# Three plain leading FFN chunks per layer instead of four, in a two-layer fp32 encoder step

### Which function is being tuned?

```python
def swiglu(x, g, w_gu, w_down):
    gu = rmsnorm(x, g) @ w_gu
    return (jax.nn.silu(gu[..., :D_FF]) * gu[..., D_FF:]) @ w_down

# in trunk(), for each layer:
    x = x + jnp.concatenate([op, om], axis=-1) @ w_out[i]   # pooling or forgetting attention, and memory attention
    x = x + swiglu(x, g_ffn[i], w_gu[i], w_down[i])
```

### Which lines change?

The leads go from four chunks to three, so chunk 3 of each layer becomes a pair, the first one. The table `prepare` is packed into three chunks; the first block set of hidden chunks (0 and 1) is no longer mixed during the leads but in the second pair, the next one (2 and 3) in the third; the set of chunks 4 and 5 stays with the pair behind chunk 5, now the fourth. Pairs from the fourth on (`late`) sum their right up block on VectorE, the first three by a DMA that accumulates. In the attentions ScalarE's two copies of turned probabilities come ahead of its two exponentials. The first layer's sum of squares of x becomes two matmuls over all rows in place of six narrower ones in four row blocks; VectorE zeroes the unused corner for it.

```diff
-    LEADS = 4
+    LEADS = 3
...
             for e in range(2):
+                if turned:
+                    add("turn_probs", r=turned.rows[e], first=turned.first and e == 0, g=before["g"])
+            for e in range(2):
                 if new:
                     add("exp", r=new.rows[e])
-                if turned:
-                    add("turn_probs", r=turned.rows[e], first=turned.first and e == 0, g=before["g"])
...
         prepare = {(0, 0): [("scale", 2), ("scale", 3), ("scale", 4), ("scale", 5)],
                    (0, 1): [("scale", 6), ("scale", 7), ("mix", 2), ("mix", 1), ("hi", 0)],
-                   (1, 0): [("mix", 3), ("mix", 6), ("hi", 1), ("hi", 2)],
-                   (1, 1): [("lo", 0), ("lo", 1), ("hi", 3), ("hi", 4)],
-                   (2, 0): [("lo", 2), ("lo", 3), ("blocks", k0), ("hi", 5), ("hi", 6)],
-                   (2, 1): [("lo", 4), ("lo", 5), ("pair", count["pair"]), ("blocks_hi", k0)],
-                   (3, 0): [("lo", 6), ("blocks_lo", k0)], (3, 1): []}
+                   (1, 0): [("mix", 3), ("mix", 6), ("hi", 1), ("hi", 2), ("lo", 0)],
+                   (1, 1): [("lo", 1), ("lo", 2), ("hi", 3), ("hi", 4)],
+                   (2, 0): [("lo", 3), ("lo", 4), ("hi", 5), ("hi", 6)],
+                   (2, 1): [("pair", count["pair"]), ("lo", 5), ("lo", 6)]}
...
-            if n == 1:
-                k = k0 + LEADS // 2 - 1
+            if n in (1, 2):
+                k = k0 + n - 1
             elif made and made.j % 2 and made.j < PLAIN0:
                 k = k0 + made.j // 2
...
                     v.tensor_scalar(ACC[0:LS, L:T], IDENT[0:LS, 0:LS], TSS[0:LS, MK + TT:MK + NT], None, ALU.mult).then_inc(x_diagonal, 1)
+                    v.memset(ACC[LS:P, L:T], 0.0).then_inc(x_diagonal, 1)
...
                 if s.m == marks["r"].m:
 
-                    pe.wait_ge(x_diagonal, 2)
-                    ones = ONES[:].bitcast(F32)
-                    for k, (lo, hi) in enumerate(halves(T)):
-                        for t0 in range(0, T, P):
-                            rows = min(P, T - t0)
-                            c0_, c1_ = max(lo, t0), min(hi, t0 + rows)
-                            if c0_ < c1_:
-                                last = t.matmul(MISC[:, s.m % 2, k, c0_ - lo:c1_ - lo], ones[0:rows], ACC[0:rows, c0_:c1_],
-                                                start=True, stop=True)
-                    last.then_inc(misc_done, 1)
-                    return
-                pe.wait_ge(sq_free, s.s)
+                    pe.wait_ge(x_diagonal, 3)
+                else:
+                    pe.wait_ge(sq_free, s.s)
                 sums(s.m, ONES[:].bitcast(F32), ACC, T)
```

More of the change, by code:

```diff
@@ L318, in feed_forward @@
                     add("prepare_" + what, layer=layer, k=k)
+        last_lead = next(s for s in reversed(steps) if s.kind == "lead")
         order, waiting = [], []
@@ L351, in feed_forward @@
                 h=layer * FC + j if which == "gu" else None, prev=prev, nxt=n + 1 < len(order),
-                alone=n == 0, bank=n % 2, side=count["acc"] % 2, before=steps[-1] if n == 0 else None,
+                alone=n == 0, bank=n % 2, side=count["acc"] % 2, before=last_lead if n == 0 else None,
                 m=count["job"], g=count["acc"], made=made, k=k,
@@ L1378, in _ @@
                     a.activation(BH[:, s.k], BT[:, s.k], ACT.Copy).then_inc(xc_hi, 1)
-                elif s.kind == "prepare_blocks_hi":
-                    blocks_hi(s.k)
                 elif s.kind == "pair":
@@ L1795, in _ @@
                     v.tensor_tensor(BL[:, s.k], BT[:, s.k], BH[:, s.k], ALU.subtract).then_inc(xc_lo, 1)
[L1796 to L1799, removed]
                 elif s.kind == "prepare_pair":
```

### What does the profiler show before the change?

The page is one execution under the profiler, slowest core; times in us unless marked ns, Lnnn a source line. Parts: engine busy times, 40 slices in busy tenths (PEclk is TensorE's granted clock), DMA queues, the critical chain, the costliest instruction groups (busy, mean ns, idle before and its releaser), DMA issues.

```text
span 1218.1 us, 23223 instructions
## 1 busy us (share of the span) xinstructions
PE 1209.8 (99%) x9044; PEld 1168.6 (96%) x9044; DVE 979.4 (80%) x1600; ACT 650.5 (53%) x1176; POOL 79.9 (7%) x110
## 2 busy tenths in 40 slices
PE   9999999999999999999999999999999999999998
PEld 8998999999999999999989986899999999999998
DVE  5777458999999999976776477557999999999973
ACT  6667335454555555555764367534455555455543
POOL 2000000001001001102001100000001000100200
PEclk9999999999999999999999999999999999999999
DMA  7343222236325433525344210023235423532623
GB/s 247 105 139 106 69 72 86 75 88 137 102 87 118 114 96 96 142 77 169 123 139 132 86 53 2 25 81 87 70 76 137 119 81 104 133 102 78 137 80 104
DMA packets 201484, 124.08 MB, mean 102 GB/s; under 512 B 6419, under 2 KB 194163, under 8 KB 201120
## 3 DMA queue, kind: packets, MB, share of 16 engines
q1 hardware_dynamic: 190048, 103.30, 28.8%
q0 software_dynamic: 11136, 19.23, 7.2%
q10 hardware_dynamic: 192, 0.06, 0.0%
HBM read 106.67 MB, written 7.94 MB: 94 GB/s over the span
## 4 chain that ended last, share of the span: by engine, by line
PE 96%; DVE 1%; ACT 1%; DMA 1%; issue 1%; SPq 0%; ACTq 0%; DVEq 0%
PE ACCP L1875 32%; PE ACCP L1896 25%; PE MISC L1896 23%; PE ACCP L2039 3%; PE ACCP L2199 3%; PE ACCP L2170 2%; PE MISC L1912 1%; PE MISC L2141 1%; PE MISC L2154 1%; DMA XR<-in_x_prompt 1%; PE MISC L2158 1%; PE ACCP L1935 1%; PE MISC L1918 1%; PE ACCP L1949 1%; PE ACCP L1886 0%
## 5 line engine op out<-in xcount | busy, mean ns | idle before, releaser
L1106 ACT ACTIVATE WH<-RAW 128x1024 fp32r<-128x1024 f32 (+2 forms) x149 | 144.3, 968 | 142.3 <-PE ACCP L1875 120.2
L1124 ACT ACTIVATE EH<-SB 128x1024 fp32r<-128x1024 f32 (+1 forms) x116 | 112.6, 971 | 158.8 <-DVE SB L1468 74.7
L1443 DVE TENSOR_TENSOR WL<-RAW,WH 128x1024 fp32r<-128x1024 f32 (+2 forms) x148 | 166.2, 1123 | 18.0 <-ACT WH L1106 16.9
L1474 DVE TENSOR_TENSOR EL<-SB,EH 128x1024 fp32r<-128x1024 f32 (+1 forms) x116 | 128.7, 1109 | 5.3 <-ACT EH L1124 3.2
L1896 PE MATMUL MISC<-BH,EH 128*128 128x288 f32 x360 | 106.7, 296 | 0.0
L1896 PE MATMUL ACCP<-BH,EH 128*128 128x288 f32 x360 | 106.6, 296 | 0.0
L1896 PE MATMUL MISC<-BL,EH 128*128 128x288 f32 x360 | 106.2, 295 | 0.0
L1896 PE MATMUL ACCP<-BL,EH 128*128 128x288 f32 x360 | 106.2, 295 | 0.0
L1896 PE MATMUL MISC<-BH,EL 128*128 128x288 f32 x360 | 105.9, 294 | 0.0
L1896 PE MATMUL ACCP<-BH,EL 128*128 128x288 f32 x360 | 105.8, 294 | 0.0
L1875 PE MATMUL ACCP<-XH,WH 128*128 128x288 f32 x480 | 104.1, 298 | 0.0
(11 more groups left out here) (380 smaller groups left out, 3439.0 us busy)
## 6 DMA issues: line engine op xcount, KB each, us to landing
RAW<-in_w_gu SPq DMA_DIRECT2D x88, 512.0 KB, 4.2
RAW<-in_w_down SPq DMA_DIRECT2D x48, 384.0 KB, 3.8
RAW<-in_w_in SPq DMA_DIRECT2D x16, 512.0 KB, 4.7
RAW<-in_w_mem_kv SPq DMA_DIRECT2D x16, 512.0 KB, 3.8
RAW<-in_w_out SPq DMA_DIRECT2D x16, 512.0 KB, 3.8
X<-PC POOLq DMA_DIRECT2D x48, 144.0 KB, 2.8
RAW<-in_w_down SPq DMA_DIRECT2D x16, 256.0 KB, 2.8
RAW<-in_w_kv SPq DMA_DIRECT2D x8, 512.0 KB, 3.8
```

What stands on the lines that cost most here:

```text
L1106: a.activation(panel_in(WH, w % SPLIT_SLOTS, p), panel_in(RAW, p % RAW_SLOTS, p), ACT.Copy).then_inc(split_ready(w, True)[0], 1)
L1124: a.activation(EH[:, first:first + n, 0:nh], mixtures(s)[:, first:first + n, 0:nh], ACT.Copy).then_inc(block_hi, n)
L1443: v.tensor_tensor(panel_in(WL, w % SPLIT_SLOTS, p), panel_in(RAW, p % RAW_SLOTS, p), panel_in(WH, w % SPLIT_SLOTS, p), ALU.subtract).then_ ...
L1474: v.tensor_tensor(EL[:, first:first + n, 0:nh], mixtures(s)[:, first:first + n, 0:nh], EH[:, first:first + n, 0:nh], ALU.subtract).then_in ...
```

### How long did it take before?

| | |
|---|---|
| median of 3 runs | 1219.89 us (1219.04 to 1220.08) |
| the profiled execution's own time | 1219.84 us |
| its span in the trace | 1218.1 us |
| TensorE busy | 1209.8 us (99%), 9044 matmuls |
| VectorE busy | 979.4 us (80%) |
| ScalarE busy | 650.5 us (53%) |
| mean DMA rate | 102 GB/s |
| chain that ended last | PE 96%, DVE 1%, ACT 1%, DMA 1%, issue 1% |
| TensorE's granted clock | 9 tenths or more in every slice |

### What did the forecast say?

TensorE was taken to bound the kernel nearly everywhere, with VectorE running beside it without a gap where the change acts. Terms -3.2 - 0.5 + 5.2 + 3.4 gave +4.9 us: 1224.8 us predicted, range 1221.5 to 1227.8.

### What happened to the run time?

Run time stayed within half a per cent, up by 0.5%.

The changed kernel takes 1225.3 us (1224.2 to 1228.5) against 1219.9 us: a ratio of 1.005, 95% interval 1.003 to 1.007. The profiled execution took 1224.24 us, its span is 1222.5 us (before: 1218.1).

The account below looks back on a forecast made before the run.

Parts of the forecast that it names:

- the ledger: Whole kernel: saved TensorE work and x's shorter sum against VectorE delays, -3.2 - 0.5 + 5.2 + 3.4 = +4.9 us.
- 3.2 us of saved matmuls: One chunk per layer: two plain panels, 2 x 6.39 us, become an 11.20 us pair; 1.58 us less TensorE work per layer.
- a wait of 2.6 us per layer in the first pair: First pair's second block needs a half-weight remainder at 870.8; VectorE starts that 0.7 us remainder only after 872.7.
- some 1.7 us before the first down pair: Three pairs with block sets in a row, VectorE falling back 1.5 us each: first down pair about 1.7 us later per layer.
- two separate costs: FFNs of both layers: first-pair stall and first-down-pair delay entered the sum as separate terms, +5.2 and +3.4 us.
- the side parts: x's sum and the attentions: one sum for x's blocks gains 0.5 us; the new order of copies and exponentials gains nothing.
- The one sum: Sum for x's blocks: 0.97 us instead of 1.48, another 0.5 us off the path.
- The copies ahead of the exponentials: Both attentions: the new order gains nothing, since TensorE has work throughout.
- the FFNs' loss: FFNs of both layers: VectorE delays of 5.2 and 3.4 us against 3.2 us of saved TensorE work.

### Why was the prediction right, and where its steps were off?

**The main cause.** Turning one plain chunk per layer into a seven-block pair took work from TensorE and gave more to VectorE, in a stretch where VectorE was idle for only 1.8 us of 53. Between the take of the third lead chunk's gate panel (the changed kernel's last lead chunk) and the first down pair, TensorE's work fell by 12 matmuls, 1.58 us, VectorE's busy time rose from 51.54 to 54.28 us, and the stretch grew from 53.32 to 55.99 us in the second layer and to 56.13 in the first. With 0.5 us per layer just behind it the two FFNs became 6.4 us longer. With some 4 us of VectorE work per layer left out behind the first pair and the same work on TensorE, the traced span fell from 1222.5 to 1217.3 us, both at full clock. With only the other two parts of the change, and four lead chunks as before, the kernel took 1217.8 us, 1.3 less than before; the conversion is the whole loss.

**Right: the ledger and the direction.** The prediction set 3.2 us of saved matmuls against a wait of 2.6 us per layer in the first pair and some 1.7 us before the first down pair, and forecast 1224.8 us (1225.3 measured). The wait in the first pair measured 2.78 us. It was read in advance from the kernel before by adding up what VectorE has to do, in its list's order, from the gate panel's end to the remainder that TensorE needs: take, split, two remainders, four mixtures, two remainders, half a remainder. The later waits came to 1.4 us more per layer at their places in the fourth pair and the first down pair. For the two FFNs the sum was +5.4 us, and 6.4 was measured; some of the difference sits in TensorE's busy time, which fell by 1.07 us in the stretch and not by 1.58.

**Wrong: two separate costs.** The prediction added the two delays as if each had its own remedy. With the last two input remainders made later, the wait in the first pair fell from 2.78 to 0.24 us, and the time stayed: 1224.5 us, and 55.97 us instead of 55.99 in the stretch. Most of the wait came back, up to half a microsecond at a time, in the next three pairs. Both delays are one cost, VectorE's total work in the stretch. That the sum came out right all the same is, by argument and not by a run, because the two were computed one after the other along the same timeline, so that together they measured the total.

**Partly open: how far less VectorE work would go.** With some 4 us of VectorE work per layer left out (remainders of the first two block sets) and two remainders of the input made later as well, the stretch shortened by 3.0 us in the second layer, not by 4: VectorE then waited 0.44 us in two pairs for ScalarE's copies, and in the first layer once 1.26 us for a weight panel. The time was 1219.8 us where I had expected 1215.5, and at full clock no better than with the work left out alone (1219.0 us). So VectorE's work sets the stretch in the changed kernel, but with less of it ScalarE's copies and the order of the list come next; which of them counts most was not separated. What a full kernel with less VectorE work would take was not tried.

**Too small: the side parts.** The one sum was put at 0.5 us; by the trace the sum fell from 1.48 to 0.97 us, and the stretch with the product around it by 0.7. The copies ahead of the exponentials were given nothing, because TensorE seemed to have work throughout the attentions; the second layer's attention fell from 74.95 to 74.04 us. TensorE's busy time there fell with it (74.04 to 73.03 us) though the work is the same: a busy share of 99% did not mean that TensorE's own work set the time, and "busy" was read as "bound". The first layer's attention did not change.

**Missed: the clock.** In the prediction a wait costs its own length. In the changed kernel a wait of 2.8 us often costs more: in one traced execution matmuls behind it ran at half the pace (0.24 us apart instead of 0.13) for 3.3 us, which put the first down pair off by 1.3 us in the first layer and 1.5 in the second. The changed kernel's eight executions lay between 1224.2 and 1228.7 us, and six of them had a mean granted clock of 0.995 to 0.998; with 20 matmuls that nobody reads put into that wait all four had 1.000 and lay between 1224.0 and 1225.1. At full clock, then, the change costs 4.4 us in the pair of traces, and 5.4 and 5.7 in the two variants without the long wait (two remainders later; the wait filled); the rest, up to about 4 us, goes with the clock. It added 1.1 us to the measured median (1224.2 us in the execution at full clock).

**Luck.** Three terms were off by about a microsecond each: the FFNs' loss was put 1.0 us too low, the side parts' gain 0.8 to 1.1 too low (1.3 us in the run with them alone, 1.6 by the trace), and the clock's 1.1 was not in the sum. The first and the third went against the second, so the forecast came within 0.5 us, closer than its terms.

The Trainium skill, "VectorE: DVE Perf Modes", section "Why `tensor_tensor` can't do 2×_2P or 4×", says that an operation on two tensors cannot use the mode that reads one tensor through both read ports, because its second tensor takes the second port. Each remainder and mixture here is an operation on two tensors. One of 1024 columns takes 1.23 us and one of 512 takes 0.69, so the price grows by about 1 ns a column; no run here tried a faster form.

### What carries over to other kernels?

Before work is moved from the busiest engine to a scheme with fewer products, add up what the scheme's preparation costs the helper engine, over the whole stretch up to the next point where both must meet, and compare it with that engine's idle time there; VectorE's share of 80% over the whole span said nothing about a stretch in which it was idle for under 2 us of 53. When a wait appears, an order that removes it helps only if the helper engine has idle time later in the stretch: check that the meeting point itself moves, not that the wait goes. Where TensorE must wait some microseconds, matmuls that nobody reads can be cheaper than letting it idle: here 20 of them in a wait of 2.8 us per layer took the median from 1227.7 to 1224.9 us.

### What did the runs show of the hardware?

After a TensorE wait of 2.8 us the granted clock was 1.00 in one traced execution of the same program and 0.66 over the next 5 us in another. Matmuls of 288 columns then followed each other by 0.24 us, which is 288 columns at 1.2 GHz, and at full pace by 0.13 us, close to the 0.12 us of 288 columns at 2.4 GHz; before the wait TensorE had been busy without a gap. The Trainium skill, "TensorE: Matmul & The Clock Gate", Part 1, gives the engine 2.4 GHz when busy and 1.2 GHz after idling; the two paces in the trace agree with these levels. The fall need not come with the wait's end: in the first layer of that second execution the matmuls behind the wait ran at full pace for 1.3 us before it. In the two kernels with this wait, the changed one and the one with less VectorE work, 14 of 18 executions had a mean granted clock of 0.994 to 0.999; in the four other variants, whose longest wait in the FFNs was 1.1 us or less, all 28 had 1.000, and the kernel before had 0.999 or 1.000 in the 32 executions beside them. That the same wait lowers the clock in some executions and not in others is what these runs show, and why was not tried.
